# State products of the second direction of a gated recurrence: one PSUM bank, or two in turn

**Profile.** The page is one execution under the profiler, slowest core; times in us unless marked ns, Lnnn a source line. Parts: engine busy times, 40 slices in busy tenths (PEclk is TensorE's granted clock), DMA queues, the critical chain, the costliest instruction groups (busy, mean ns, idle before and its releaser), DMA issues.

```text
span 1300.5 us, 22827 instructions; the slowest of 8 cores (1292.0 to 1300.5 us)
## 1 busy us (share of the span) xinstructions
PE 1049.7 (81%) x7568; PEld 548.5 (42%) x7568; DVE 654.7 (50%) x1079; ACT 710.2 (55%) x1108; POOL 502.1 (39%) x549
## 2 busy tenths in 40 slices
PE   1478998899999999598767657474778888799998
PEld 0134444555555665243324324242434444344443
DVE  0437887233443344345446657556456666344355
ACT  0157886889989999266555746564234444311100
POOL 2135655201110000033465555655167777422332
PEclk9779999899999999699967778876589999999999
DMA  9941110843440000200220200006682221640058
GB/s 177 157 111 61 54 66 1 104 69 56 83 81 3 2 2 2 33 1 1 25 25 2 25 1 2 1 1 122 114 205 106 97 98 68 120 64 1 1 185 284
DMA packets 58484, 84.79 MB, mean 65 GB/s; under 512 B 17409, under 2 KB 43649, under 8 KB 58241
## 3 DMA queue, kind: packets, MB, share of 16 engines
q0 software_dynamic: 40848, 33.75, 18.4%
q1 hardware_dynamic: 17522, 49.59, 12.1%
HBM read 100.30 MB, written 16.79 MB: 90 GB/s over the span
## 4 chain that ended last, share of the span: by engine, by line
PE 56%; DVE 12%; issue 9%; ACT 9%; DMA 8%; POOL 4%; DVEq 1%; ACTq 0%; POOLq 0%; SPq 0%
PE psum L555 12%; PE psum L544 7%; PE psum L778 6%; PE psum L826 4%; PE psum L840 4%; PE psum L761 4%; PE psum L811 4%; DMA arena<-ada_w 3%; PE psum L635 2%; DVE arena L1302 2%; DMA arena<-x 2%; PE psum L626 2%; PE psum L515 2%; DVE arena L1347 2%; PE psum L617 2%
## 5 line engine op out<-in xcount | busy, mean ns | idle before, releaser
L957 ACT ACTIVATE arena<-psum 128x1024 bf16<-128x1024 f32 x288 | 270.9, 1050 | 21.9 <-PE psum L544 21.4
L555 PE MATMUL psum<-arena 128*128 128x129 bf16 x2304 | 186.1, 222 | 9.6 <-DVE arena L1224 7.0
L555 PEld LDWEIGHTS psum<-arena 128*128 128x128 bf16 x2304 | 132.1, 98 | 80.1 <-issue 79.9
L515 PE MATMUL psum<-arena 128*128 128x512 bf16 x544 | 124.4, 388 | 0.0
L544 PE MATMUL psum<-arena 64*128 64x512 bf16 x576 | 113.6, 387 | 2.2 <-ACTq L467 1.3
L778 PE MATMUL psum<-arena 128*128 128x512 bf16 x384 | 89.3, 391 | 17.0 <-ACT arena L1079 17.0
L1532 POOL TENSOR_TENSOR arena<-arena 128x4 f32<-128x4 f32 x16 | 20.4, 1272 | 209.9 <-DVE arena L1250 209.9
L608 PE MATMUL psum<-arena 128*128 128x512 bf16 (+1 forms) x320 | 86.2, 422 | 6.0 <-DMA arena<-even_w_in 4.5
L1690 POOL TENSOR_TENSOR arena<-arena 128x512 bf16<-128x512 f32 (+1 forms) x40 | 42.9, 1071 | 123.1 <-ACT arena L1024 123.1
L515 PEld LDWEIGHTS psum<-arena 128*128 128x128 bf16 x544 | 53.5, 100 | 63.0 <-issue 5.4
L1224 DVE COPY arena<-psum 128x390 f32<-128x390 f32 (+1 forms) x48 | 21.9, 512 | 98.7 <-PE psum L555 98.7
(11 more groups left out here) (199 smaller groups left out, 2021.5 us busy)
## 6 DMA issues: line engine op xcount, KB each, us to landing
arena<-x SPq DMA_DIRECT2D x48, 512.0 KB, 3.9
arena<-ada_w POOLq DMA_DIRECT2D x12, 1024.0 KB, 11.3
x<-arena SPq DMA_DIRECT2D x16, 512.0 KB, 3.4
out<-arena SPq DMA_DIRECT2D x16, 512.0 KB, 4.9
arena<-odd_w_in POOLq DMA_DIRECT2D x7, 1024.0 KB, 23.5
arena<-even_w_in POOLq DMA_DIRECT2D x6, 1024.0 KB, 51.3
arena<-even_w_in POOLq DMA_DIRECT2D x12, 256.0 KB, 6.0
arena<-ada_b SPq DMA_DIRECT2D x8, 256.0 KB, 5.4
```

Source lines behind the costliest of these rows:

```text
L515: ins = pe.matmul(bank(b), lhsT=hT[:, k, t * 128:(t + 1) * 128], rhs=wA[:, k, g * 512:(g + 1) * 512], start=(k == 0), stop=(k == 7))
L555: ins = pe.matmul(acc(m, t)[:, 0:129], lhsT=Et[n % 3][:, m, t * 128:(t + 1) * 128], rhs=vaug[:, j, h, 0:129], start=(j == 0 and s % 3 == 0 ...
L957: act.activation(out=Et[n % 3], in_=psum[:, b:b + 2, :], func=AF.Exp).then_inc(sem["expd"], 1)
```

**Old kernel.**

| what | before |
|---|---|
| time, median of 3 runs (lowest to highest) | 1304.23 us (1302.58 to 1306.05) |
| the profiled execution's own time | 1301.6 us |
| its span, slowest core | 1300.5 us |
| PE busy | 1049.7 us, 81% |
| ACT busy | 710.2 us, 55% |
| DVE busy | 654.7 us, 50% |
| POOL busy | 502.1 us, 39% |
| granted TensorE clock, slowest core, mean | 0.908 |
| line 1347 (state updates), 128 instructions | 44.2 us busy |
| line 662 (state products), 136 instructions | 17.0 us busy, 42.2 us idle before |

**Reference program.**

```python
def hgrn2_scan(q, k, v, log_f, s0):
    ...
    def step(S, inp):
        qb, kb, vb, gb = inp
        G = jnp.cumsum(gb, axis=2)
        ...
        o = jnp.einsum('bhts,bhsv->bhtv', A, vb) + jnp.einsum('bhtk,bhkv->bhtv', qb * jnp.exp(G), S)
        G_last = G[:, :, -1:, :]
        S_new = jnp.exp(G_last[:, :, 0, :])[..., None] * S + jnp.einsum('bhsk,bhsv->bhkv', kb * jnp.exp(G_last - G), vb)
        return S_new, o
    S_fin, oc = lax.scan(step, s0, (to_chunks(q), to_chunks(k), to_chunks(v), to_chunks(log_f)))
...
o_f, S_f = hgrn2_scan(qh, heads(k_f, B_KEY_DIM), vh, heads(g_f, B_KEY_DIM), s0_fwd)
o_b, S_b = hgrn2_scan(flip(qh), flip(heads(k_b, B_KEY_DIM)), flip(vh), flip(heads(g_b, B_KEY_DIM)), s0_bwd)
return o_f + flip(o_b), S_f, S_b
```

**Modification.** The bank of direction 1 becomes 4 for groups 0, 2 and 4 of a head and 5 for groups 1 and 3, for TensorE, which writes it, and for VectorE, which reads it. Direction 0 stays in bank 3. `bank_wait(b)` waits for the last reader of bank b by TensorE's own record, `free[b]`.

```diff
         def states(h, d, g):
-            b = 3 + d
+            b = 3 + d + (g % 2 if d else 0)
             pu = bank(b).rearrange("p (j c) -> p j c", c=128)
             bank_wait(b)
...
         def chain(h, d, g):
-            pu = bank(3 + d).rearrange("p (j c) -> p j c", c=128)
+            pu = bank(3 + d + (g % 2 if d else 0)).rearrange("p (j c) -> p j c", c=128)
             q.wait_ge(sem["u_mm"][d], h * 5 + g + 1)
```

**Effect.** The edit saved 1.5% of the run time.

The changed kernel takes 1284.62 us (median of 4 runs, 1284.05 to 1287.7) against 1304.56 us before (4 runs, 1302.58 to 1306.05). The ratio is 0.9853, 95% interval 0.9836 to 0.9871: 19.9 us less between the medians. In some executions of the experiments the cores of one or both dies show a lower granted clock and the time is 2 to 9% longer; those are left out everywhere, so two kernels are given by the two executions that are left of each.

A forecast was written before the change was run, and what follows sets the result against it. In the recurrence no engine is full; a chain of waits hopping between engines bounds it. Three heads' 14 us plus the last head's 3.2 us, together 17 us, gave 1288 us, range 1283 to 1296.

The forecast's parts named there:

- The third group's updates starting 2.2 us earlier, from VectorE's waits in slot 3: Recurrence, second direction: VectorE loses idle 0.91 and 1.66 us, so third-group updates start near 762.9 instead of 765.11.
- The fifth group's release one group earlier, 2.5 us: TensorE's fifth group of state products waits for the third group's updates, not the fourth's, going out near 764.7.
- The copy 4.7 us earlier in three heads, 14 us: ScalarE's transposed-key copy starts near 765.1 instead of 769.77, and what follows moves with it; three heads give 14 us.
- The last head, four hops of 0.8 us, 3.2 us: Last head, no other work beside it: groups 2.61 us apart for 1.70 us updates; four hops lose about 0.8 each.
- 17 us, all on the path: Recurrence: the three heads' 14 us and the last head's 3.2 us together shorten the path by 17 us.
- GpSimd giving back 1 to 2 us: Recurrence: GpSimd, its order unchanged, may give back 1 to 2 us of the gain.
- The sharing of bank 5 with the first score product costs nothing: First score product of an output group: sharing bank 5 costs nothing, as the fourth group's updates are over by then.
- The clock as a way to slower: Projections behind the recurrence: denser work could draw the clock grant down, giving 1310 us; slower overall was given 0.02.

**Why the prediction was right.**

**The main cause.** The changed kernel takes 1284.6 us instead of 1304.6, and 17.1 us of the gain lie in the recurrence. With one bank TensorE could issue the fifth group of state products only after VectorE's updates of the fourth, and ScalarE's next transposed-key copy, which overwrites what those products read, stood behind it: 28.7 us in three heads, 15.5 us after the change. That copy set the pace in three of four heads. With the single bank left in place and only that copy given a tile of its own, the recurrence took 333.0 us, as with the two banks (333.0 us) and against 350.1 us before, although TensorE still stood 43.3 us for the bank. With the two banks and the copy alone held back by 1.5 us in each of the three heads it took 337.6 us.

The terms below are measured on the slowest core of each kernel, in each head from its first state copy (line 1340) to the last of its 16 further state updates (line 1347). A slot is one of the ten steps in which the engines work through a head; the five groups of the head before stand in slots 3 and 4.

**The third group's updates starting 2.2 us earlier, from VectorE's waits in slot 3.** The prediction took these waits (0.91 us before the second group's updates, 1.66 us before the query product of line 1327) as gone. Right in kind, a little too large in two of three heads. In the head that was followed the query product lost its 1.66 us wait and the second group's updates their 0.91 us, but the updates of the third group came only 1.6 us earlier relative to the head's first state copy (7.09 us after it, 8.69 before). The scan in between (line 1302) went from 1.22 to 1.63 us, the small copy behind it from 0.27 to 0.48 us, and the scan now waits 0.25 us for ScalarE. The prediction had kept the old durations. In the first head it was 2.26 us all the same, because there was more to lose: TensorE's eight matmuls of line 617 took 3.59 us there, at a granted clock of 0.51 between 676 and 683 us (1.00 is the upper of its two levels, 2.4 GHz, and 0.50 the lower, 1.2 GHz), and 2.92 us in the head that was followed (0.66 between 758 and 763 us). In both heads TensorE had stood for the bank just before, 5.3 and 7.1 us. So VectorE had waited 2.33 us for them in the first head and not 1.66.

**The fifth group's release one group earlier, 2.5 us.** From the third group's updates to the key copy it was 4.66 us and is 2.14 us: 2.52 us. The estimate is met.

**The copy 4.7 us earlier in three heads, 14 us.** Measured by the copy's distance from the head's first state copy: 4.93, 4.12 and 4.16 us, 13.2 us. All of it reached the head's last update (4.94, 4.13, 4.17 us). The estimate was 0.8 us too large.

**The last head, four hops of 0.8 us, 3.2 us.** Measured 2.8 us, from 10.25 to 7.44 us: three hops gave 0.8 us each, the last one 0.4.

**17 us, all on the path.** The four heads give 16.0 us between those marks on the slowest cores. In the mean of the eight cores they give 16.4 us, and the rest of the recurrence 0.7 us, together 17.1 us. That the sum fits more closely than its terms is luck: the 0.7 us outside the heads were in no term. Moving the second group alone to the other bank took 6.9 us off it, moving the fourth alone 8.6 us.

**GpSimd giving back 1 to 2 us.** In slot 3 two of its multiplies (line 1714) took 1.45 us longer, but the next one (line 1677) 0.8 us less, so little of it was left, and it was hidden: ScalarE still waited 5.1 us for the fifth group, and GpSimd 3.8 us for ScalarE behind that. What reached the path was the 0.6 us on VectorE named above.

**The sharing of bank 5 with the first score product costs nothing.** The score products (line 678) are TensorE's next use of banks 5 and 4. Right for the head that was followed, not quite for the last one. In the head that was followed the first of them, on bank 5, went without a wait for VectorE before and after, and only the second one, on bank 4, waited for the head's last update, which came earlier by the whole shift. In the last head the first one now waits 1.61 us for the fourth group's updates; before, it stood behind the fifth state product, which waited for the same updates. From the head's last update to the last transposed output it takes 25.7 us in the mean of the cores, 25.4 before. The two other kernels whose fourth group stands in bank 5 have 25.7 us too, the two whose fourth group stands in bank 4 have 25.4 and 25.5. So the sharing left some 0.3 us on the path there, which the prediction had put at nothing.

**The clock as a way to slower.** It did not come. The mean granted clock of the dies was 0.911 and 0.909 before, 0.915 and 0.920 after, and the stretch behind the recurrence took 360.1 us instead of 362.0. These 1.9 us were not forecast and are more than half of the 3.4 us by which the time lies below the predicted 1288, so that the time came out below 1288 is in part luck. The granted clock goes with them. In the first 44 us of that stretch it was 0.86 on all eight cores before. After, it was 0.87 on three cores, which took 361.2 to 361.4 us for the stretch, 0.92 on four (359.7 to 360.8 us) and 0.96 on one (356.5 us). Why it rose isn't shown: the kernel with the copy's own tile shortened the recurrence as much, kept 0.86 or 0.87 on all eight cores and took 362.7 us behind it.

The Trainium skill, in "Perfetto Trace Analysis", section "Matmuls", advises rotating independent matmul groups through different PSUM banks so that one group is read out while the next is computed. This case's trace agrees on the overlap (42.0 us of TensorE's wait became 15.3) and adds that most of the cost here was not the wait itself but what it held back on ScalarE: with 43.3 us of it left in place the recurrence was just as short.

**What to carry to other kernels.**

When an engine works in program order through groups that share one buffer, ask what later in its queue, or released by its last group, someone else is waiting for; most of the price of the shared buffer can be that wait, and not the idle time of the engine. Here TensorE's idle time for the bank was 42.0 us, the stage became 17.1 us shorter, and only 2.8 us of that came in the one head without such a copy. A second bank and a second tile for the copy that overwrites the operands are two ways to the same 17 us here; look for the last thing that holds the wait back, and free that. To price a removed wait, take the shift at the place where the chain leaves the group and follow it one mark further: here 4.1 us at the copy were 4.1 us at the last update, and a hold of 1.5 us at the copy was 1.25 us there.

**What the runs showed of the hardware.**

Instructions of VectorE and GpSimd that overlapped took longer, in most cases the one that started second. In the kernel before, the scan (line 1302) ran after the multiplies of line 1714 had all but passed (start, duration, instruction):

```profile
761.21 1.83 POOL L1714 TENSOR_TENSOR arena<-arena 128x384 bf16<-128x384 f32 x2
762.92 1.22 DVE L1302 TENSOR_TENSOR_SCAN arena<-arena 128x516 f32<-128x516 bf16 x1
763.15 1.41 POOL L1677 TENSOR_TENSOR arena<-arena 128x256 bf16<-128x256 bf16 x1
764.32 0.27 DVE L1310 COPY arena<-arena 128x16 f32<-128x16 f32 x1 [0.17 <-DVE arena L1302]
```

With the two banks they overlap:

```profile
754.72 0.62 POOL L1696 TENSOR_TENSOR arena<-arena 128x256 bf16<-128x256 bf16 x1 [0.20 <-POOL arena L1690]
754.79 1.63 DVE L1302 TENSOR_TENSOR_SCAN arena<-arena 128x516 f32<-128x516 bf16 x1 [0.25 <-ACT arena L982]
755.29 3.28 POOL L1714 TENSOR_TENSOR arena<-arena 128x384 bf16<-128x384 f32 x2
756.59 0.48 DVE L1310 COPY arena<-arena 128x16 f32<-128x16 f32 x1 [0.17 <-DVE arena L1302]
...
758.54 0.61 POOL L1677 TENSOR_TENSOR arena<-arena 128x256 bf16<-128x256 bf16 x1
```

The same two GpSimd instructions of line 1714 took 3.28 us instead of 1.83 (1.75 instead of 0.83, and 1.57 instead of 1.04), the scan 1.63 instead of 1.22. The multiply of line 1696 started 0.07 us before the scan and kept its 0.62 us; the first multiply of line 1714 started 0.5 us after it. In the kernel before, the multiply of line 1677 started 0.23 us after the scan: it took 1.41 us instead of the 0.61 that it took when it did not overlap the scan, and the scan kept its 1.22 us. Not every overlap shows it: the small copy of line 1310 started inside that multiply, at 764.32 us, and kept 0.27 us. With only the second group moved, where VectorE's wait in slot 3 is gone too, the same instructions took 3.28 and 1.64 us. With only the fourth group moved, where VectorE still stood in slot 3, they were back at 1.83 and 1.22 us. The Trainium skill, in "SBUF — State Buffer", section "SBUF: two separate sides", says that VectorE and GpSimd share a pair of ports as an exclusive lock, which a VectorE operation with two inputs in SBUF takes too when the GpSimd operation reads SBUF, and that whichever starts first keeps it. For the scan the trace agrees: it kept 1.22 us when it started first and took 1.63 us when it started 0.07 us after the multiply. That it is a lock and not a shared rate was not tested.

What stays open: the changed kernel still stands 15.5 us at the key copy. The two banks and the copy's own tile together were not run.
